# Half-chunk loads, a longer warm-up, and three reorderings in a one-layer decoder step on eight cores

## The diff under test

Chunks 1 and 2 are loaded as two halves with a semaphore each, as chunk 0 was already. The warm-up ahead of the first load grows from 10 to 15 matmuls. The sum over the squares of the previous rows follows the key/value chunk, where it stood inside it. ScalarE loads the Gelu table and evicts the gating values ahead of its first weight split. Chunk 6 is split and chunk 5 whole, where it was the other way round; VectorE's part of that split follows the attention masks. The second norm's sum stands inside the first up chunk, after 12 of its 16 matmuls, where it followed the chunk.

```diff
 W_UP, X_UP = 256.0, 16.0
 BACK = 1 / (W_UP * X_UP)
 MERGED = BACK / 2
-WARM_UP = 10
+WARM_UP = 15
 C_Q, C_KV, C_GV, C_U, C_GB, C_GA = 0, 2, 3, 5, 7, 11
...
 CHUNKS = C_DN + 12
 NCC = 3
 UNNORMED = 3
+STATS_AT = (1, 4)
 UP_WHOLE = (0, 1, 2, 5, 8, 10, 14, 17, 19, 21, 23)
-WHOLE = tuple(range(C_U)) + (C_U + 1, C_GB, C_O) + tuple(C_UP + j for j in UP_WHOLE)
+WHOLE = tuple(range(C_U)) + (C_U, C_GB, C_O) + tuple(C_UP + j for j in UP_WHOLE)
 SPLIT = [c for c in range(CHUNKS) if c not in WHOLE]
...
     bs_in, bs_odd, bs_rdy, bd_zero, bd_rdy, rope_rdy = (
         sem("bs_in"), sem("bs_odd"), sem("bs_rdy"), sem("bd_zero"), sem("bd_rdy"), sem("rope_rdy"))
     stored, eps_set = sem("stored"), sem("eps_set")
-    w0_in = sem("w0_in")
+    half_in = [sem(f"half_in{i}") for i in range(3)]
     hi_done, lo_done, w_used = sem("hi_done"), sem("lo_done"), sem("w_used")
...
             sp.dma_start(X[:, 4 * i:4 * i + 4, :], x_own[:, 4 * i:4 * i + 4, :]).then_inc(x_in[i], 16)
         load_x(0)
-        sp.dma_start(W[:, 0, 0:CH // 2], w_first[0]).then_inc(w0_in, 16)
+        sp.dma_start(W[:, 0, 0:CH // 2], w_first[0]).then_inc(half_in[0], 16)
         load_x(1)
         sp.dma_start(W[:, 0, CH // 2:CH], w_first[1]).then_inc(w_in[0], 16)
-        load_w(1)
-        load_w(2)
+        for c in (1, 2):
+            sp.dma_start(W[:, c, 0:CH // 2], w_all[c - 1][:, 0:CH // 2]).then_inc(half_in[c], 16)
+            sp.dma_start(W[:, c, CH // 2:CH], w_all[c - 1][:, CH // 2:CH]).then_inc(w_in[c], 16)
         sp.dma_start(Xp[:, :, :], x_prev).then_inc(x_in[2], 16)
         sp.dma_start(ropesb[0:32, :, :], rope).then_inc(rope_in, 16)
         load_w(3)
...
         act.wait_ge(w_used, C_KV + 1)
         swap(lambda r: Ksw[r, :], lambda r: PS[r, 2, 0:TK]).then_inc(k_swap, 1)
         split_h(1)
-        split_hi()
-
-
+        act.wait_ge(ones_set, 1)
+        A(warm[:, :], ones[:, 0:1], ACT.Gelu_apprx_tanh)
         act.wait_ge(w_used, C_GV + 2)
         A(gvT[:, :, :], PH[:, 4:6, :, 0:T].rearrange("p b h c -> p (b h) c"), ACT.Gelu_apprx_tanh).then_inc(gv_rdy, 1)
-
+        split_hi()
         for g in range(KVH):
             act.wait_ge(nm_done, g + 1)
...
         dve.wait_ge(att_in, 16)
         V.tensor_copy(Kc[:, P:P + 1], K[:, S:T]).then_inc(kc_rdy, 1)
         split_h(1)
-        split_lo()
         dve.wait_ge(vt_done, 1)
         V.tensor_copy(V2[:, :, :].rearrange("p a c -> p (a c)"), PS[:, 0, 0:2 * P])
         V.tensor_copy(VE[:, :], PS[0:EX, 0, 2 * P:3 * P]).then_inc(v_rdy, 1)
...
             STT(nm[:, g, :], mx[:, g, :], -SCALE, snk[:, 0, heads], ALU.mult, ALU.min).then_inc(nm_done, 1)
             dve.wait_ge(nm_done, g + 1)
             TT(es[:, g, :], nm[:, g, :], snk[:, 1, heads], ALU.add).then_inc(esin_done, 1)
+        split_lo()
         dve.wait_ge(se_done, 1)
         TT(Pe[:, :], PS[0:ER, 5, 0:T + P], bandE[:, :], ALU.add).then_inc(maskedE, 1)
         dve.wait_ge(maskedE, 1)
...
         pe.wait_ge(ones_set, 1)
         for _ in range(WARM_UP):
             MM(PS[:, 5, 0:P], ones[:, :], ones[:, :], start=True, stop=True)
-        pe.wait_ge(w0_in, 16)
-        for h in range(2):
-            if h:
-                wait_w(C_Q)
-            for k in range(KT):
-                pe.wait_ge(h0_rdy, k + 1)
-                last = whole(C_Q, h * KT + k, half(0, h), gained(k), k == 0, k == KT - 1)
-        last.then_inc(w_used, 1)
-        pe.wait_ge(ss_done, 1)
-        MM(PS[:, 7, 0:T], ones[:, :], ssum[:, 0:T], start=True, stop=True).then_inc(stat_done, 1)
-        pair(C_Q + 1, 1, gained)
-        wait_w(C_KV)
+        for c in (C_Q, C_Q + 1):
+            for h in range(2):
+                pe.wait_ge(*((half_in[c], 16) if h == 0 else (w_in[c], 16)))
+                for k in range(KT):
+                    pe.wait_ge(h0_rdy, k + 1)
+                    last = whole(c, h * KT + k, half(c, h), gained(k), k == 0, k == KT - 1)
+            last.then_inc(w_used, 1)
+            if c == C_Q:
+                pe.wait_ge(ss_done, 1)
+                MM(PS[:, 7, 0:T], ones[:, :], ssum[:, 0:T], start=True, stop=True).then_inc(stat_done, 1)
         for first_k, c in ((1, slice(0, T)), (KT + 1, slice(T, TK))):
             for h in range(2):
+                pe.wait_ge(*((half_in[C_KV], 16) if h == 0 else (w_in[C_KV], 16)))
                 for k in range(KT):
                     pe.wait_ge(h0_rdy, first_k + k)
                     last = whole(C_KV, h * KT + k, PS[:, 2 + h, c], H0[:, k, c], k == 0, k == KT - 1)
-                if first_k > 1 and h == 0:
-                    pe.wait_ge(ss_done, 2)
-                    MM(PS[:, 6, T:TK], ones[:, :], ssum[:, T:TK], start=True, stop=True).then_inc(stat_done, 1)
         last.then_inc(w_used, 1)
+        pe.wait_ge(ss_done, 2)
+        MM(PS[:, 6, T:TK], ones[:, :], ssum[:, T:TK], start=True, stop=True).then_inc(stat_done, 1)
         pe.wait_ge(h_rdy, 1)
         for i in range(2):
             pair(C_GV + i, 4 + i, own)
...
         qz = Qz[:, :, :].rearrange("p e h -> p (e h)")
         MM(PS[0:ER, 5, 0:T], qz, K[:, 0:T], start=True, stop=True)
         MM(PS[0:ER, 5, T:T + P], qz, Kc[:, 0:P], start=True, stop=True).then_inc(se_done, 1)
-        pe.wait_ge(hs_rdy, 1)
         for i in range(2):
+            if i:
+                pe.wait_ge(hs_rdy, 1)
             pair(C_U + i, 6 + i, own, Hh, Hl)
         pe.wait_ge(v_rdy, 1)
...
         for j in range(NPAIR):
             if j >= 7:
                 pe.wait_ge(*z_of(j - 7))
-            if j < UNNORMED:
-
-                pair(C_UP + j, up_bank(j), lambda k: H1[:, k, :], ready=(lambda k: (h1_rdy, k + 1)) if j == 0 else None)
+            if j == 0:
+                wait_w(C_UP)
+                for h in range(2):
+                    for k in range(KT):
+                        if h == 0:
+                            pe.wait_ge(h1_rdy, k + 1)
+                        if (h, k) == STATS_AT:
+                            pe.wait_ge(ss_done, 3)
+                            MM(PS[:, 7, 0:T], ones[:, :], acc[:, 0, :], start=True, stop=False)
+                            MM(PS[:, 7, 0:T], ones[:, :], acc[:, 1, :], start=False, stop=True).then_inc(stat_done, 1)
+                        last = whole(C_UP, h * KT + k, half(up_bank(0), h), H1[:, k, :], k == 0, k == KT - 1)
+                last.then_inc(w_used, 1)
+            elif j < UNNORMED:
+                pair(C_UP + j, up_bank(j), lambda k: H1[:, k, :])
             else:
                 if j == UNNORMED:
                     pe.wait_ge(h_rdy, 2)
                 if C_UP + j in part:
                     pe.wait_ge(hs_rdy, 2)
                 pair(C_UP + j, up_bank(j), own, Hh, Hl)
-            if j == 0:
-                pe.wait_ge(ss_done, 3)
-                MM(PS[:, 7, 0:T], ones[:, :], acc[:, 0, :], start=True, stop=False)
-                MM(PS[:, 7, 0:T], ones[:, :], acc[:, 1, :], start=False, stop=True).then_inc(stat_done, 1)
```

## What the kernel has to compute

```python
h = rms_norm(x, g_mix)
z = h @ w_in                      # columns: gMLP u | gMLP v | q | k | v | gate_A | gate_B
u, vg = gelu(u), layer_norm(gelu(v))
y_a = spatial_gate(u, vg, w_s, b_s)           # causal 128 x 128 mix within a chunk, times u
y_b = sliding_window_attention(rotary(q), rotary(k), v, sinks)
x = x + (sigmoid(gate_A) * (y_a @ w_pa) + sigmoid(gate_B) * (y_b @ w_pb)) @ w_o
h = rms_norm(x, g_ffn)
c = causal_conv_width_3(h @ w_up)             # 1024 -> 6144
x = x + (gelu(c[:, :3072]) * c[:, 3072:]) @ w_down
y = rms_norm(x, g_final)
```

## The kernel as it stood

| what | value |
|---|---|
| time, median of 3 runs | 220.64 us (219.91 to 220.84) |
| time of the profiled execution | 220.19 us |
| its span on the slowest core | 218.5 us (cores 215.8 to 218.5) |
| TensorE busy | 206.1 us, 94% |
| VectorE busy | 181.5 us, 83% |
| ScalarE busy | 158.3 us, 72% |
| memory traffic | 65.48 MB, 300 GB/s in the mean |
| DMA engines' busy share, slices 2 to 16 of 40 (5.5 to 87.4 us) | nine tenths or more in each |
| granted TensorE clock, mean of each core | 0.983 to 0.995 |

### Profiler output for the unedited kernel

One profiled execution on the slowest core, in us unless ns is written; L12 is line 12 of the kernel. 1 busy time (PEld: TensorE's weight loads), 2 busy tenths in 40 slices (PEclk: granted clock), 3 DMA queues, 4 the chain that ended last, 5 costly groups with the idle time before them and its releaser, 6 DMA issues.

```text
span 218.5 us, 6323 instructions; the slowest of 8 cores (215.8 to 218.5 us)
## 1 busy us (share of the span) xinstructions
PE 206.1 (94%) x2688; PEld 200.8 (92%) x2688; DVE 181.5 (83%) x349; ACT 158.3 (72%) x257; POOL 33.8 (15%) x62
## 2 busy tenths in 40 slices
PE   7799899999989899999999999999999998999980
PEld 7689898999689799999999999999999998999980
DVE  2516699899999987987799969999997999899744
ACT  3136696999986577317599699899988995888540
POOL 1050100040000000000006502515453121000000
PEclk9999999999999999999999999999999999999996
DMA  6999999999999999789999999999999999994302
GB/s 156 272 329 300 351 336 324 342 328 341 337 351 330 352 322 322 277 268 273 357 357 280 333 330 327 348 328 337 348 328 348 337 330 334 328 346 148 125 3 98
DMA packets 10927, 65.48 MB, mean 300 GB/s; under 512 B 1366, under 2 KB 2287, under 8 KB 3474
## 3 DMA queue, kind: packets, MB, share of 16 engines
q1 hardware_dynamic: 10750, 65.05, 89.8%
q10 hardware_dynamic: 148, 0.02, 0.1%
HBM read 63.85 MB, written 1.21 MB: 298 GB/s over the span
## 4 chain that ended last, share of the span: by engine, by line
PE 60%; DMA 17%; DVE 15%; issue 3%; ACT 2%; SPq 1%; DVEq 0%; ACTq 0%
PE PS L838 21%; PE PS L843 12%; PE PS L845 12%; PE PS L844 12%; DMA W<-in_every 11%; DMA Xp<-in_every 7%; DVE Wl L546 6%; DVE cc L783 2%; PE PS L907 1%; ACT Wh L323 1%; DVE ssum L597 1%; DVE H L593 1%; DVE bst L670 1%; DVE Gl L794 1%; DVE H L595 1%
## 5 line engine op out<-in xcount | busy, mean ns | idle before, releaser
L546 DVE SCALAR_TENSOR_TENSOR Wl<-W,Wh 128x2048 f16<-128x2048 f32 x40 | 92.0, 2306 | 2.9 <-ACT Wh L323 2.7
L323 ACT ACTIVATE Wh<-W 128x2048 f16<-128x2048 f32 x40 | 75.7, 1902 | 11.5 <-DMA W<-in_every 11.4
L838 PE MATMUL PS<-H,W 128*128 128x131 f32 (+1 forms) x608 | 73.0, 279 | 2.0 <-DMA W<-in_every 2.0
L838 PEld LDWEIGHTS PS<-H,W 128*128 128x128 f32 x608 | 71.0, 193 | 2.6 <-DMA W<-in_every 2.5
L843 PE MATMUL PS<-Hh,Wh 128*128 128x131 f16 x336 | 59.9, 223 | 1.6 <-ACT sig L406 0.9
L845 PE MATMUL PS<-Hh,Wl 128*128 128x131 f16 x336 | 59.9, 221 | 0.0
L844 PE MATMUL PS<-Hl,Wh 128*128 128x131 f16 x336 | 59.9, 220 | 0.0
L843 PEld LDWEIGHTS PS<-Hh,Wh 128*128 128x128 f16 x336 | 32.6, 97 | 3.2 <-ACT sig L406 1.9
L528 POOL TENSOR_TENSOR cc<-cc,cq 128x2 f32<-128x2 f32 x24 | 19.0, 792 | 105.4 <-ACT cc L460 105.4
L843 PE MATMUL PS<-Gh,Wh 128*128 128x131 f16 x192 | 33.9, 223 | 0.7 <-DVE Gl L794 0.5
L845 PE MATMUL PS<-Gh,Wl 128*128 128x131 f16 x192 | 33.9, 221 | 0.0
(11 more groups left out here) (208 smaller groups left out, 276.7 us busy)
## 6 DMA issues: line engine op xcount, KB each, us to landing
W<-in_every SPq DMA_DIRECT2D x58, 1024.0 KB, 13.6
W<-in_every SPq DMA_DIRECT2D x2, 512.0 KB, 6.9
X<-in_every SPq DMA_DIRECT2D x2, 262.0 KB, 4.7
out_y<-X SPq DMA_DIRECT2D x2, 262.0 KB
Xp<-in_every SPq DMA_DIRECT2D x1, 512.0 KB, 14.6
ws<-in_every SPq DMA_DIRECT2D x1, 512.0 KB, 17.2
out_gm_prompt<-vn SPq DMA_DIRECT2D x1, 256.0 KB
convsb<-in_every SPq DMA_DIRECT2D x1, 144.0 KB, 17.8
```

The source lines that it names most:

```text
L323: A(Wh[:, s % NH, :], W[:, c % NW, :], ACT.Copy, scale=W_UP).then_inc(hi_done, 1)
L546: STT(Wl[:, s % NH, :], W[:, SPLIT[s] % NW, :], W_UP, Wh[:, s % NH, :], ALU.mult, ALU.subtract)\
L838: return MM(out, W[:, c % NW, blk(i)], x, start=first, stop=last)
```

## A guess before measuring

TensorE, busy 206.1 of 218.5 us, was taken as the bound, with a landing chunk near 72 us absorbing most of the early gain. 220.64 - 0.4 = 220.2 us, range 218.5 to 221.3.

## Timing with the edit

Change in run time: +0.77%.

The changed kernel is slower: 221.56 us in the median of 10 runs (220.93 to 222.23) against 219.72 us for the kernel before (10 runs, 219.34 to 220.84). The ratio is 1.0077, with a 95% interval of 1.0055 to 1.0099, about 1.7 us.

A forecast was written before the change was run, and what follows sets the result against it.

The forecast's parts named there:

- 0.54 us of wait removed: First 45 us: TensorE's wait of 0.54 us for chunk 1 goes away, as the chunk comes in halves.
- at the same time whatever TensorE did earlier: Near 72.4 us: the chunk issued at 56.18 lands at 70.52 us regardless, since its 14.32 us is a queue.
- whole before split costs nothing in total: Gating chunks: taking chunk 5 whole costs TensorE nothing in total.
- the moved remainder: Chunk 6's remainder amid the softmax holds up layer norm, later splits and chunk 17's issue: about 222 us; slower had 0.13.
- Little of that reaches the end: From the first 45 us to the end: the earlier gain mostly becomes longer waiting at 72.4 us; 0.4 us counted.
- The head: First 45 us: fewer waits and a quicker first chunk, less added warm-up, gain 1.2 to 1.9 us when gating chunks end.
- its wall: At 72.4 us: TensorE's wait for ScalarE's tanh, behind a split and landing chunk, grows from 0.9 to 2 or 3 us.
- the 0.4 us counted for it and small shifts: Behind 72.4 us: second norm's sum about 0.9 us earlier, off the chain; with small shifts 0.4 us gained.
- Ten more passes: Warm-up: ten more passes at 0.23 us each, 2.3 us, first product at about 8.1 us instead of 7.25.
- the 3.7 expected: First chunk: a longer warm-up brings its 32 passes from 5.24 us to near 3.7 us.
- The removed wait of 0.64 us for the sum of squares: First 45 us: most of TensorE's 0.64 us wait for the sum of squares goes away.

## Review

### Why the prediction was wrong

220.2 us was forecast, with a range of 218.5 to 221.3 and 57% for no change; 221.56 us was measured, 0.77% slower. The forecast started from 220.64 us, the median of 3 runs; that of 10 is 219.72, so it meant 0.2% faster. The change has two costs in its first 50 us, each large enough alone, and the prediction priced the first as a gain and the second as a 13% chance. With both taken out of the changed kernel the ratio is 1.0009 (0.9987 to 1.0031).

**The main cause: loading chunks 1 and 2 in halves makes what stands behind them in the queue land late.** The prediction counted the halves as 0.54 us of wait removed. That wait is still 0.51 us, as TensorE gets there sooner. The kernel before with half loads alone is slower by 0.70% (interval 0.41 to 1.00). Adding them to a kernel with the warm-up and moved sums takes it from 1.0009 to 1.0104, and adding them where chunk 6 is split as well takes it from 1.0040 to 1.0077. The first use of the previous rows moves from 18.5 us to 19.4 in the mean of the cores, and with half loads it came at 19.4 to 19.9 in all four kernels that had them, against 18.4 to 19.0 in the five that had not. It is not these rows alone: chunks 4 to 7, behind them in the queue, land 1.1 to 1.2 us later in the mean (chunk 5 at 30.4 us for 29.2), and chunk 17, which the prediction had landing "at the same time whatever TensorE did earlier", at 69.9 for 69.3 us. The chain of waits of the kernel before already began with the landing of the previous rows, 3.71 + 14.57 us, and ran through 18.37, 21.19 and 23.10 us to the gating chunks. It was not used: the prediction looked at TensorE's own waits for weights and took the next landing, the one that counted, as given.

**How this lateness becomes time is shown in part.** With half loads alone TensorE waited up to 2.25 us for the sum over the previous rows where it had waited 0.89 at most, and in three of the eight cores the granted clock then fell to the lower level for 3.4 us: 10.95 us to the transposes of v, against 9.32 in the others. These three had the longest spans, 220.1 to 221.8 us. With the warm-up and moved sums too, it was a wait of 0.85 us for the gating values, behind ScalarE's split of a chunk 5 that landed late, that was followed by 6.8 us at the lower level in the slowest core. In the changed kernel neither happened: all its cores have 1.00 in every window from 8 to 80 us. Its TensorE begins the transposes of v and chunk 5 no later than with whole loads (31.9 and 35.7 us against 31.9 and 35.8), and what the half loads cost is in the slowest core, which sets the time: 219.9 us against 219.0, the average core 218.1 against 217.9. Through which wait the slowest cores lose it stays open. The lateness of the sum's product is not it by itself: with only that product moved behind the key/value chunk it came 1.6 us later, and the ratio was 0.9995.

**The second cause: the remainder of chunk 6 comes too late.** The prediction said that whole before split costs nothing in total, and named the moved remainder only as the strongest way to be slower, through the layer norm, at about 222 us. The direction was right and the place nearer: VectorE makes the remainder behind eight masks, from 38.65 to 40.85 us, and TensorE, free of chunk 5, stands still for 1.22 us in every core and again near 50 us. Splitting chunk 6 in place of chunk 5, with the reorderings that belong to it, costs 0.61% (0.39 to 0.83) on the kernel before.

**They do not add up.** With both, the change costs 0.77%, less than the 1.31% of the two alone. With half loads and chunk 5 still split first, TensorE waits for the gating values instead, as above; the exchange takes that wait and the fall of the clock behind it away and puts its own waits in place. On top of half loads it changes 1.0104 to 1.0077, within the two intervals. So the exchange is a trade, the half loads a plain loss.

**"Little of that reaches the end" failed for the gain and for the loss.** The head did gain: TensorE began the attention transposes 0.7 us earlier in the mean, about half of the 1.2 to 1.9 us that the prediction put on it. It was lost again by 43.6 us, at TensorE's wait for the remainder near 41 us, and not at 72 us, where the prediction had its wall. That wall, a wait of 0.9 us for ScalarE behind a landing chunk, was read from the one core shown; none of the other seven cores of the kernel before has it. Without it, 1.1 us of lateness at chunk 15 went through to the last norm (1.0 us). It does appear in other kernels: with neither chunk 5 nor 6 split, four cores waited 0.35 to 0.82 us for ScalarE's tanh between 69 and 74 us, and with half loads alone three cores 0.36 to 0.96 us. TensorE was not clearly earlier there (in the cores that waited, the transposes of gating v began at 42.3 to 44.2 us, for 42.5 to 43.6 in the kernel before), so the head's gain is not what brings it; what does is not shown. Nor did the second norm's sum, 0.9 us nearer to chunk 15, give any of the 0.4 us counted for it and small shifts: from chunk 15 to the last norm it takes 135.4 us in both kernels.

**The warm-up did more than was said, and for less.** Ten more passes were priced at 0.23 us each, 2.3 us; all 30 took 5.47 us where 20 took 4.64, so 0.83 (1.0 in the mean of the cores). The first product was not delayed (7.10 us for 7.25). The first chunk's products took 4.35 us for 5.88 in the mean of the cores, not quite the 3.7 expected, and ended 1.0 us earlier. Between 8 and 12 us three of the eight cores of the kernel before had a mean granted clock of 0.57 to 0.62, of the levels of 1.2 and 2.4 GHz a mix of both, after a pause of 1.45 to 2.0 us behind the warm-up; after the change all eight had 1.00. The clock rows do not tell all of it, as the five others, with 1.00 there, also took 5.2 to 6.9 us for that chunk. Neither the warm-up nor the second norm's sum was run alone; with the moved sums, and without the two costs above, the warm-up made no gain that can be seen (1.0009).

**The removed wait of 0.64 us for the sum of squares was no gain.** In the changed kernel 0.49 us of it is still there. Moved behind the key/value chunk, the product runs later, 24.9 us in the mean against 23.3 (0.4 us of that belongs to a later landing on that chip), and ScalarE and VectorE get their factor later; alone it made a ratio of 0.9995 (0.9966 to 1.0023).

### What to carry to other kernels

Before a load is cut so that its first part comes sooner, see what stands behind it in the queue and which of those landings the chain of waits begins with: the bytes ahead of that one must not get slower. A wait of TensorE that is moved out of its stream is not a gain of its length: 0.64 us of it gave nothing here. And a new wait can cost more than its length, where the granted clock falls behind it: 1.6 us more after one of 2.25 us, in three cores of four that had it. A wall that is to absorb something must be seen in the rows of all cores, not of the slowest alone, and a split moved on VectorE is late by whatever now stands ahead of it there.

### What the runs showed of the hardware that was not expected

With chunks 1 and 2 in halves of 512 KB the queue moved less. In the mean of the cores, the kernel before reads 307 GB/s from 8 to 12 us and the changed one 286; from 16 to 20 us it is 329 and 298, with 321 and 332 between; over the first 20 us 263 and 254. All four kernels with halves have 275 to 286 and 288 to 301 GB/s in the first and last of these windows, all five others with chunks in one piece 304 to 307 and 323 to 334. The DMA engines are busy all the while (share 1.02 and 0.99 from 8 to 12 us), so it is no lack of issued work.

The mean hides how uneven it is. Of the cores 0 and 1, 2 and 3, 4 and 5, 6 and 7, in each of the four kernels with halves one of the two moved 199 to 265 GB/s from 8 to 12 us and the other 299 to 353; with whole loads all cores had 281 to 334. In the changed kernel the four cores with the low rate (213 to 254) first used the previous rows at 19.6 to 19.9 us and the four with the high one at 18.8 to 19.3, though the core that issued them last (6.23 us) used them first. So within this kernel the landing goes with the rate and not with the time of issue.

The windows of the slowest cores from 8 to 12 us, before and after (last columns: granted clock, DMA share, GB/s):

```profile
8.00:12.00 4.00, 4.00 (x29) 4.00 (x28) 2.77 (x5) 0.64 (x1) 0.28 (x1) 1.00 1.02 304
```

```profile
8.00:12.00 4.00, 3.62 (x29) 3.12 (x27) 2.62 (x5) 0.53 (x2) 0.00 (x0) 1.00 0.97 237
```

The Trainium skill, page "DMA: Bandwidth & Descriptors", section "Measured (HBM→SBUF, 128 partitions, SWDGE, issued from GpSimd)", advises transfers of 1 MiB or more for three quarters of the peak; the rates from 8 to 12 and from 16 to 20 us go the same way, those between do not. Whether size, row length or the count of issues is at work here stays open.

Two transfers of 64 partitions in place of one of 128 were worse: in the mean of the cores 2 to 7 235, 228 and 203 GB/s in the three windows from 8 to 20 us, where the kernel before has 307, 321 and 329. The Trainium skill, page "SBUF — State Buffer", section "Door 1: The DMA port swizzle (why `[64,N]` ≈ `[32,N]`)", says that partitions 0 to 63 reach only half of the memory's DMA ports; the trace agrees in direction, though two such transfers followed each other in the queue and the loss was between a quarter and two fifths, not a half.
